# A transformer layer in fp32 on eight cores: the order of the start and of the lone key stage, block 3's base sweep on GpSimd, and the low halves of the attention's and output's weights on VectorE

## The chip, the cores and the metric

One Trainium2 chip, eight cores. Each core runs the same program on its own data; there is no traffic between the cores. The time is device microseconds of the slowest core, for one launch. Engines: TensorE (PE; PEld is its weight load), VectorE (DVE), ScalarE (ACT), GpSimd (POOL), SyncE (SP), which issues nearly all DMAs.

## What is computed

One decoder layer over 2048 tokens of width 1024, in float32, cut to what matters here:

```python
mod = silu(c) @ W_ada + b_ada            # -> shift1, scale1, gate1, shift2, scale2, gate2
h = rms_norm(x, g1) * (1 + scale1) + shift1
proj = h @ w_in                          # attention q k v, delta q k v, beta, decay, z, gates A and D
oA = sliding_window_attention(...)       # window 128, QK-norm, partial rotary, sinks
# gated delta rule, in chunks of 64 tokens:
qkv = silu(causal_conv4(dn_qkv)); q, k = l2_norm(q), l2_norm(k)
L = strict_lower(kb @ k.T * decay)       # kb = k * beta
T = inverse(I + L)                       # triangular
u, w = T @ (v * beta), T @ (kb * exp(gc))
for chunk in chunks:                     # serial
    v_new = u - w @ state
    o     = q_dec @ state + a_intra @ v_new
    state = state * chunk_decay + k_dec.T @ v_new
merged = sigmoid(gA) * (oA @ Wb[A]) + sigmoid(gD) * (oD @ Wb[D])
x = x + gate1 * (merged @ w_out)
x = x + gate2 * swiglu(rms_norm(x, g2) * (1 + scale2) + shift2)
```

## The kernel before

**Who computes what.** Each core owns 256 tokens, the last two tiles of its four blocks of 512 tokens (a tile has 128). The blocks in front are run for the delta rule's state alone. So a core does the keys, values, beta and decay of all four blocks, and the queries, the attention, the branch and output projections and the feed-forward part of its own 256 tokens.

**Matmuls in three passes.** A float32 product is made of three passes over rounded halves: hi x hi, lo x hi, hi x lo. The weights come as units of 512 KB (128 x 1024) into a ring of RING = 3 buffers, `w_raw`. ScalarE makes the high half (`high(g)`, L725), and another engine the low half as raw minus high (`low(g)`: VectorE at L1186; for the 20 units from FILL_SPLIT = G_FILL + 2 on GpSimd, L648). `weights_ready(g)` on TensorE waits for the low half. SP loads unit g + 3 into a buffer once unit g is done. The first eight units (keys and values) are made once, and their halves are stored in DRAM and loaded again for blocks 1 to 3.

**The stages, in order.**
- *Start.* SP loads c, positions, x of block 0 (2 MB) and the first four pieces of W_ada into `ada_buf` (8 MB), with w_raw 0 to 2 among and behind them, then the constants (w_ba, gains, taps, dng, snk, al, dtb). Four conditioning turns make shift1 and scale1: TensorE sums rows (L1751) into PSUM, ScalarE keeps them (`keep_rows`, L767), TensorE forms the product (L1778), VectorE adds the bias (`modulation`, L1194). Then `norm_apply(0)`: VectorE scales slice by slice (L1225), ScalarE makes the high halves (L746), VectorE the low ones (L1232). ScalarE's order is high(0), high(1), keep_rows(0 to 3), the norm's highs, then the copy of w_ba and the activations for decay and rotary angles (L774 to L779). VectorE does the four modulations, norm_apply, low(0), low(1), and then some 40 small operations on w_ba, taps and the angles (L1262 to L1298).
- *stage_a(b)*: eight units of projections to keys and values (L1809), `beta_decay` (L1827) behind the first of them, and the convolutions on VectorE and ScalarE (L1317, L794; tanh at L798). `norm_spread` (L1793) spreads the next block's norm factors over the partitions.
- *The lone key stage*, `stage_b_alone(0)`: four tiles, each with turned keys (L1881), squares (ScalarE, L880), norms, `keys_decayed` (ScalarE, L889), decay matrices (L915), grams (L1916) and `key_products` (VectorE, L1411), whose result `ck_nt` is the matrix to be inverted. Between its tiles the norm of block 1 is applied. For blocks 1 to 3 the same work is woven into other stages. Then SP gathers the 32 x 32 diagonal bases through DRAM (L545, L547).
- *The sweep.* `sweep_bases` inverts the bases of a block in 31 steps of two small operations (multiply, L460; add, L463), each after the other, with 31 to 256 elements in each of 64 partitions. For blocks 0 to 2 GpSimd does it while stage_a of the next block runs; for block 3 VectorE does it, in five pieces inside its part of the attention. `end_inverse` (L838) on ScalarE copies the result; it goes through DRAM, and matmuls put the bases together. `stages_c_b` then runs a block's four serial chunks.
- *Block 3* has, instead of another projection stage, the attention: `prepare` (norm and rotary), `max_scores`, `exponentials` (L1062), `invert_sum` on GpSimd (L676), `normalise` (L1068), `split_probs`. Twenty fill units (z and the branch gates) lie as `tick(j)` on TensorE and ScalarE between these steps. Then come the serial chunks of block 3 (`residual`, `merge_t`, `update_state`, `merge_u`) with the other ticks, then branch, output and feed-forward projections.

**What sets the order.** Each engine's program is written out by hand and runs in that order; the engines meet at semaphores. SP's one queue also serves in order: a load that waits for its buffer holds up all loads behind it. On GpSimd, `key_root`, the powers of the norms, the sweeps and its lows share one order in the same way. On ScalarE, `end_inverse(3)` stands behind exponentials(2,1) and ahead of the next unit's high and normalise(2,1).

## Time and profile before

| | before |
|---|---|
| times of three runs | 999.26, 1003.47, 1033.34 us; median 1003.47 |
| profiled execution | 1002.08 us, its span 1000.4 us on core 2 |
| spans of cores 0 to 7 | 994.6, 982.4, 1000.4, 979.7, 997.4, 980.1, 979.1, 994.5 us |
| mean granted clock of cores 0 to 7 | 0.872, 0.881, 0.865, 0.893, 0.871, 0.902, 0.900, 0.872 |
| busy on core 2 | PE 818.0 us (82%), DVE 526.4 (53%), ACT 423.9 (42%), POOL 200.5 (20%) |
| chain that ended last | PE 50%, DVE 14%, issue 9%, ACT 9%, DMA 7%, POOLq 4% |

How to read it: times are microseconds from the span's start. A row of a timeline has the start, the time busy, the engine, the line, what it writes and reads, how often, and in brackets how long the engine stood idle before it and which engine's result ended that. An x after a number counts instructions. The chain goes back from the last instruction, at each step to what released it. The granted clock is the share of full speed that TensorE was allowed.

### The profile page before, as it was taken

How to read it: one execution, taken by the hardware profiler on the slowest of the kernel's cores; microseconds unless marked ns; L12 is line 12 of the kernel's file. 1: busy time of each engine (PE TensorE's matmuls, PEld its weight loads, DVE VectorE, ACT ScalarE, POOL GpSimd, SP SyncE). 2: the span in 40 equal slices, each digit the busy share in tenths (PEclk: the TensorE clock that was granted, in tenths of full speed). 3: DMA queues.
4: the chain of work that ended last, by engine and by line, in shares of the span. 5: the costliest groups of instructions: out<-in, count | busy, mean ns of one | idle time of the engine just before them, and what ended most of it. 6: DMA issues, size and time to landing. Idle time of an engine off the chain costs nothing.

```text
span 1000.4 us, 15206 instructions; the slowest of 8 cores (979.1 to 1000.4 us)
## 1 busy us (share of the span) xinstructions
PE 818.0 (82%) x5651; PEld 701.1 (70%) x5651; DVE 526.4 (53%) x1128; ACT 423.9 (42%) x960; POOL 200.5 (20%) x255
## 2 busy tenths in 40 slices
PE   1258957985899868999788975679979799999997
PEld 0126844774576756767687764568979799999997
DVE  2036765275265663756654568812258665555554
ACT  2125647245154372533442443363334354444442
POOL 1000001483004830058100024243520000000000
PEclk9557985997589995899895987787999889999999
DMA  8807783444623536235540232133335446556552
GB/s 248 283 1 230 231 287 114 150 166 88 249 85 109 208 92 246 85 106 190 160 135 1 87 104 84 46 93 96 106 118 160 144 127 186 178 185 190 179 183 103
DMA packets 65003, 145.88 MB, mean 146 GB/s; under 512 B 31264, under 2 KB 32416, under 8 KB 62880
## 3 DMA queue, kind: packets, MB, share of 16 engines
q1 hardware_dynamic: 64352, 144.86, 45.6%
q8 instruction: 45, 0.74, 0.3%
q14 instruction: 30, 0.25, 0.1%
q10 hardware_dynamic: 576, 0.04, 0.0%
HBM read 132.29 MB, written 12.58 MB: 145 GB/s over the span
## 4 chain that ended last, share of the span: by engine, by line
PE 50%; DVE 14%; issue 9%; ACT 9%; DMA 7%; POOLq 4%; SPq 2%; DVEq 2%; POOL 1%; ACTq 0%
PE ps L1809 23%; PE ps L1925 7%; PE ps L2251 6%; DMA w_raw<-in_wstream 4%; DVE acc L1317 3%; POOLq L459 2%; POOLq L462 2%; PE ps L1765 2%; DVE tmp_c L460 2%; DMA ada_slab<-in_ada_w 1%; DVE inv_c L463 1%; PE ps L1916 1%; PE ps L1778 1%; DVE xs L1225 1%; SPq L564 1%
## 5 line engine op out<-in xcount | busy, mean ns | idle before, releaser
L1809 PE MATMUL ps<-h_hi,w_hi 128*128 128x256 f32 (+2 forms) x800 | 267.5, 334 | 23.8 <-DVE w_lo L1186 14.2
L1809 PE MATMUL ps<-h_lo,w_hi 128*128 128x256 f32 (+2 forms) x800 | 262.5, 328 | 0.0
L1809 PE MATMUL ps<-h_hi,w_lo 128*128 128x256 f32 (+2 forms) x800 | 262.1, 328 | 0.0
L1809 PEld LDWEIGHTS ps<-h_hi,w_hi 128*128 128x128 f32 x800 | 160.5, 201 | 40.0 <-DVE w_lo L1186 14.3
L725 ACT ACTIVATE w_hi<-w_raw 128x1024 fp32r<-128x1024 f32 x120 | 126.6, 1056 | 118.4 <-PE ps L1809 56.7
L1809 PEld LDWEIGHTS ps<-h_hi,w_lo 128*128 128x128 f32 x800 | 160.5, 201 | 10.8
L1809 PEld LDWEIGHTS ps<-h_lo,w_hi 128*128 128x128 f32 x800 | 160.8, 201 | 10.0
L1186 DVE TENSOR_TENSOR w_lo<-w_raw,w_hi 128x1024 fp32r<-128x1024 f32 x100 | 122.4, 1226 | 85.0 <-ACT w_hi L725 84.8
L1317 DVE SCALAR_TENSOR_TENSOR acc<-cin,taps,acc 128x512 f32<-128x512 f32 (+1 forms) x108 | 84.3, 780 | 8.0 <-ACT acc L794 2.5
L460 POOL TENSOR_TENSOR tmp_c<-nt_c,inv_c 64x31 f32<-64x31 f32 (+15 forms) x93 | 57.6, 619 | 44.5 <-DMA nt_c<-scratch_nt 31.0
L789 ACT ACTIVATE cin<-ps 128x512 f32<-128x512 f32 x32 | 19.1, 598 | 107.9 <-PE ps L1809 47.4
L463 POOL TENSOR_TENSOR inv_c<-inv_c,tmp_c 64x31 f32<-64x31 f32 (+15 forms) x93 | 60.2, 648 | 13.5 <-issue 0.4
L657 POOL TENSOR_TENSOR d_rt<-d_ss,plus_half 128x4 f32<-128x4 f32 x16 | 16.1, 1007 | 225.9 <-DVE d_ss L1398 225.9
L648 POOL TENSOR_TENSOR w_lo<-w_raw,w_hi 128x1024 fp32r<-128x1024 f32 x20 | 47.8, 2393 | 61.4 <-ACT w_hi L725 61.4
L2251 PE MATMUL ps<-hid_hi,w_hi 128*128 128x256 f32 x176 | 49.8, 283 | 0.0
L2251 PE MATMUL ps<-hid_lo,w_hi 128*128 128x256 f32 x176 | 49.8, 283 | 0.0
L2251 PE MATMUL ps<-hid_hi,w_lo 128*128 128x256 f32 x176 | 49.8, 283 | 0.0
L746 ACT ACTIVATE h_hi<-xs,mod_bm 128x256 fp32r<-128x256 f32 x64 | 28.6, 500 | 45.7 <-DVE xs L1225 45.7
L1778 PEld LDWEIGHTS ps<-of,ada_sum 128*128 128x128 f32 x96 | 15.7, 248 | 32.9 <-ACT ada_sum L767 32.8
L1778 PE MATMUL ps<-of,ada_sum 128*128 128x1 f32 x96 | 16.5, 293 | 23.5 <-ACT ada_sum L767 23.5
L653 POOL TENSOR_TENSOR n_rs<-n_ss,minus_half 128x4 f32<-128x4 f32 x4 | 4.1, 1013 | 153.8 <-DVE n_ss L1218 153.8
L1765 PE MATMUL ps<-ada_slab,cs 128*32 128x512 f32 x128 | 25.2, 771 | 11.1 <-DMA ada_slab<-in_ada_w 6.7
(307 smaller groups left out, 1498.0 us busy)
## 6 DMA issues: line engine op xcount, KB each, us to landing
w_raw<-in_wstream SPq DMA_DIRECT2D x120, 512.0 KB, 3.7
ada_slab<-in_ada_w SPq DMA_DIRECT2D x32, 512.0 KB, 4.8
w_hi<-kept_hi SPq DMA_DIRECT2D x24, 512.0 KB, 4.7
w_lo<-kept_lo SPq DMA_DIRECT2D x24, 512.0 KB, 5.9
xs<-in_x SPq DMA_DIRECT2D x8, 1024.0 KB, 10.1
ada_buf<-in_ada_w SPq DMA_DIRECT2D x8, 1024.0 KB, 23.0
xt<-in_x_tok SPq DMA_DIRECT2D x12, 512.0 KB, 5.6
kept_hi<-w_hi SPq DMA_DIRECT2D x8, 512.0 KB, 4.2
```

Source lines behind the costliest of these rows:

```text
L460: eng.tensor_tensor(step, nt_c[:, c, c + 1:BASE].unsqueeze(2).to_broadcast([NBASE * NC, n, w]), inv_c[:, c:c + 1, 0:w].to_broadcast([NBASE ...
L463: last = eng.tensor_tensor(inv_c[:, c + 1:BASE, 0:w], inv_c[:, c + 1:BASE, 0:w], step, ALU.add)
L648: pool.tensor_tensor(w_lo[g % RING][:, :], w_raw[g % RING][:, :], w_hi[g % RING][:, :].bitcast(fp32), ALU.subtract).then_inc(w_low_pool, 1)
L725: act.activation(w_hi[g % RING][:, :], w_raw[g % RING][:, :], ACT.Copy).then_inc(w_high, 1)
L746: last = act.activation(h_hi[:, k, cols], xs[:, k, cols], ACT.Identity, bias=mod_bm[:, HALVES * b + half, k:k + 1])
L1186: dve.tensor_tensor(w_lo[g % RING][:, :], w_raw[g % RING][:, :], w_hi[g % RING][:, :].bitcast(fp32), ALU.subtract).then_inc(w_low, 1)
L1317: last = dve.scalar_tensor_tensor(a, cin[n % 2][:, k:k + width], taps[:, c, k:k + 1], a, ALU.mult, ALU.add)
L1765: last = pe.matmul(bank(0)[rows, :], cs[:, k:k + 1].to_broadcast([P, 32]), ada_slab[s % 2][:, k % 2, :], start=(k < 4), stop=(k >= 4))
L1778: last = pe.matmul(place[:, k:k + 1], ada_sum[:, k * P:k * P + P], of_32[:, 0:1], start=True, stop=True)
L1809: last = pe.matmul(dst, w, (lo if part == 1 else hi)(k), start=(first and k == kk[0] and part == 0), stop=(final and k == kk[-1] and part ...
L1925: last = pe.matmul(dst[:, h, :], lhs(h), rhs(h), start=True, stop=True)
L2251: last = pe.matmul(half_bank(4 + k // 2, k % 2), w, (hid_lo if part == 1 else hid_hi)[:, i % 3, :], start=(i == 0 and part == 0 and k % 2 ...
```

## The change

1. *Start.* SP loads w_ba and the six constants ahead of ada_buf. The second half of the last piece of ada_buf gets a semaphore of its own (`ada_last`), and turn 3 waits for it only at its fifth matmul. ScalarE copies w_ba and takes the first activation before keep_rows(0), the sines after it; high(0) stands after keep_rows(1), high(1) after keep_rows(2). VectorE does the small operations first, low(0) and low(1) after modulation 1 and 2, and norm_apply last.
2. *Lone key stage.* norm_spread(1) on TensorE moves behind the grams of tile 0. Block 1's norm is applied two slices a tile (before: three ahead of the stage, then three and two). keys_decayed of these four tiles moves from ScalarE (four activations) to VectorE (one multiplication of 128 x 512); TensorE waits for the squares too.
3. *SP in blocks 0 to 2.* The stores of kept units 5 to 7 move behind the loads of the next x; slabs of W_ada now alternate with the loads of units (before: three units, then six slabs).
4. *Block 3.* GpSimd does the whole sweep, in pieces of 10, 12 and 9 steps, with the four `invert_sum` between them and the three `attention_power` ahead. All `low`s of GpSimd move to VectorE: eight in its part of the attention, two ahead of merge_t, ten in the serial chunks, one of three at the place of a drain.

```diff
@@ SP, start
+            sp.dma_start(w_ba[:, :, :], w_ba_cols).then_inc(w_ba_in, 16)
+            for dst, src in ((gains, qkg), (taps, conv_w), (dng, dn_g)):
+                sp.dma_start(dst[:], src).then_inc(consts_in, 16)
+            for dst, src in ((snk, sinks), (al, a_log), (dtb, dt_bias)):
+                sp.dma_start(dst[:, :], src.to_broadcast([P, src.shape[1]])).then_inc(consts_in, 16)
             for k in range(ADA_FIRST):
...
             load_unit(1)
             load_unit(2)
-            sp.dma_start(w_ba[:, :, :], w_ba_cols).then_inc(w_ba_in, 16)
...
@@ ACT, start
-            high(0)
-            high(1)
+            act.wait_ge(w_ba_in, 16)
+            act.activation(ba_w[:, :, 0:BA], w_ba[:, :, :], ACT.Copy).then_inc(ba_high, 1)
...
+            keep_rows(0)
             act.wait_ge(ang_done, 1)
             act.activation(sinb[:, :, :], ang_r[:, :, :], ACT.Sin)
             act.activation(cosb[:, :, :], ang[:, :, :], ACT.Sin).then_inc(early_act, 1)
+            keep_rows(1)
+            high(0)
+            keep_rows(2)
+            high(1)
+            keep_rows(3)
+            for k in range(KD):
+                norm_high(0, k)
@@ DVE, start (behind the small operations)
+            modulation(0)
+            modulation(1)
+            low(0)
+            modulation(2)
+            low(1)
+            modulation(3)
...
+            norm_apply(0, 0, KD)
@@ ACT, lone key stage
             def stage_b_alone(b):
-                norm_some(b + 1, 0)
                 for t in range(NT):
                     keys_squares(b, t)
-                    keys_decayed(b, t)
                     decays_and_values(b, t)
                     if t % 2:
                         keep_rows(ADA_FIRST + t // 2)
-                    if t < 2:
-                        norm_some(b + 1, t + 1)
+                    norm_high(b + 1, 2 * t)
+                    norm_high(b + 1, 2 * t + 1)
@@ DVE, lone key stage
+            def keys_decayed(b, t):
+                c = NT * b + t
+                dve.wait_ge(k_sq, c + 1)
+                dve.tensor_tensor(ck_kd[:, c % KEPT], m(KEYS), over_heads(g_ed[:, b, t, :]), ALU.mult).then_inc(kd_ready, 1)
...
                     keys_norms(b, t)
+                    keys_decayed(b, t)
                     key_products(b, t)
@@ SP, blocks 0 to 2
-                load_for(n + KVT)
-                load_for(n + KVT + 1)
-                load_for(n + KVT + 2)
-                for k in range(2, 2 * SLABS):
-                    load_slab(2 * SLABS * b + k)
+                if b == 0:
+                    for u in range(KVT - RING, KVT):
+                        keep_unit(u)
+                for k in range(1, SLABS):
+                    load_slab(2 * SLABS * b + 2 * k)
+                    load_slab(2 * SLABS * b + 2 * k + 1)
+                    load_for(n + KVT + k - 1)
@@ POOL, block 3
+            for t in range(NPOS):
+                attention_power(t)
+            sweep_bases(pool, NB - 1, 0, 10)
+            invert_sum(1, 0)
+            invert_sum(1, 1)
+            sweep_bases(pool, NB - 1, 10, 12)
+            invert_sum(2, 0)
+            invert_sum(2, 1)
+            sweep_bases(pool, NB - 1, 22, BASE)
@@ DVE, block 3
-                counts = (6, 0, 6, 7) if t == 1 else (6, 6, 0, 0)
+                g = FILL_SPLIT + 4 * (t - 1)
+                low(g)
                 sink_column(t)
-                sweep_bases(dve, NB - 1, swept, counts[0])
                 max_scores(t, 0)
+                low(g + 1)
                 if t == 1:
                     prepare(2)
-                sweep_bases(dve, NB - 1, swept + counts[0], counts[1])
                 max_scores(t, 1)
...
+                low(g + 2)
+                split_probs(t, 0)
+                split_probs(t, 1)
+                low(g + 3)
+            low(FILL_SPLIT + 4 * OT)
+            low(FILL_SPLIT + 4 * OT + 1)
             c = NT * (NB - 1)
             merge_t(c)
...
@@ PE, lone key stage
                 turn_values(0, t)
                 key_grams(0, t)
+                if t == 0:
+                    norm_spread(1)
```

ScalarE's program at the start, before: the squares of the norm (`n_sq`), then the first two units' high halves, then the four `keep_rows` (into `ada_sum`), then the norm's highs (`h_hi`).

```order
L734 ACTIVATE n_sq<-xs 128x512 [waits n_added] x3
L725 ACTIVATE w_hi_52<-w_raw_49 128x1024 [waits w_loaded0]
L725 ACTIVATE w_hi_53<-w_raw_50 128x1024 [waits w_loaded1]
L767 ACTIVATE ada_sum<-ps 128x512 [waits ada_rows]
L767 ACTIVATE ada_sum<-ps 128x512 [waits ada_prod,ada_rows] x3
L746 ACTIVATE h_hi<-xs,mod_bm 128x256 [waits n_scaled]
```

The same place in the changed kernel, whose line numbers are some 20 lower:

```order
L715 ACTIVATE n_sq<-xs 128x512 [waits n_added] x3
L739 ACTIVATE ba_w<-w_ba 128x8x8 [waits w_ba_in]
L741 ACT_TABLE_LOAD
L741 ACTIVATE nea<-al 128x4 [waits consts_in]
L750 ACTIVATE ada_sum<-ps 128x512 [waits ada_rows]
L754 ACT_TABLE_LOAD
L754 ACTIVATE sinb<-ang_r 128x24 [waits ang_done]
L755 ACTIVATE cosb<-ang 128x24
L750 ACTIVATE ada_sum<-ps 128x512 [waits ada_prod,ada_rows]
L706 ACTIVATE w_hi_52<-w_raw_49 128x1024 [waits w_loaded0]
L750 ACTIVATE ada_sum<-ps 128x512 [waits ada_prod,ada_rows]
L706 ACTIVATE w_hi_53<-w_raw_50 128x1024 [waits w_loaded1]
```

The first `keep_rows` stood behind both high halves and now stands behind the constants; the high halves stand between the turns.

GpSimd's program at block 3, before: the attention's norm powers (`a_rs`), `low`s of fill units (`w_lo`), and the reciprocals of `invert_sum` (`a_sm`).

```order
L671 TENSOR_TENSOR a_rs<-a_ss,minus_half 128x2 [waits at_ssq]
L671 TENSOR_TENSOR a_rs<-a_ss,minus_half 128x10 [waits at_ssq]
L648 TENSOR_TENSOR w_lo_57<-w_raw_51,w_hi_54 128x1024 [waits w_high]
L671 TENSOR_TENSOR a_rs<-a_ss,minus_half 128x10 [waits at_ssq]
L648 TENSOR_TENSOR w_lo_55<-w_raw_49,w_hi_52 128x1024 [waits w_high]
L676 TENSOR_TENSOR a_sm<-a_sm,minus_one 128x4 [waits exped] x2
```

The changed kernel, the end of the sweep's first piece and the start of its second; the sweep's first operation stands right behind the third `a_rs`.

```order
L456 TENSOR_TENSOR tmp_c<-nt_c,inv_c 64x207
L459 TENSOR_TENSOR inv_c<-inv_c,tmp_c 64x23x9
L456 TENSOR_TENSOR tmp_c<-nt_c,inv_c 64x220
L459 TENSOR_TENSOR inv_c<-inv_c,tmp_c 64x22x10
L668 TENSOR_TENSOR a_sm<-a_sm,minus_one 128x4 [waits exped] x2
L456 TENSOR_TENSOR tmp_c<-nt_c,inv_c 64x231
```

The `low`s are gone from GpSimd, and the reciprocals stand behind ten and 22 steps of the sweep.

VectorE's program in the lone key stage, before, from tile 0 to tile 1: the products `ck_nt`, block 1's norm (`xs` scaled, `h_lo`), the next tile's norms (`d_ss`).

```order
L1411 SCALAR_TENSOR_TENSOR ck_nt<-ps,g_nbr,t_dT 128x128 x3
L1225 SCALAR_TENSOR_TENSOR xs<-ps,mod_a,xs 128x512
L1225 SCALAR_TENSOR_TENSOR xs<-ps,mod_a,xs 128x512 [waits x_loaded1]
L1232 SCALAR_TENSOR_TENSOR h_lo<-xs,mod_bm,h_hi 128x256 [waits n_high]
L1232 SCALAR_TENSOR_TENSOR h_lo<-xs,mod_bm,h_hi 128x256
L1225 SCALAR_TENSOR_TENSOR xs<-ps,mod_a,xs 128x512
```

The changed kernel, tile 1, with the new multiplication into `ck_kd`:

```order
L1376 TENSOR_SCALAR d_ss<-k_len 128x4 [waits k_root,k_sq]
L1378 RECIPROCAL d_rk<-d_ss 128x4
L1380 TENSOR_TENSOR g_br<-g_b,d_rk 128x4
L1381 TENSOR_TENSOR g_nbr<-g_nb,d_rk 128x4
L1440 TENSOR_TENSOR ck_kd<-ps,g_ed 128x512 [waits k_sq]
L1389 SCALAR_TENSOR_TENSOR ck_nt<-ps,g_nbr,t_dT 128x128 [waits decays,gram]
L1389 SCALAR_TENSOR_TENSOR ck_nt<-ps,g_nbr,t_dT 128x128 x3
L1200 SCALAR_TENSOR_TENSOR xs<-ps,mod_a,xs 128x512
L1207 SCALAR_TENSOR_TENSOR h_lo<-xs,mod_bm,h_hi 128x256 [waits n_high]
```

One multiplication is added ahead of the products, and two slices of norm follow each tile's products instead of two or three after the first two tiles and three ahead of the stage.

## Rows read from the trace of the kernel before

**Rows 1.** Timeline of TensorE, 0 to 90 us; columns as told above.

```profile
63.48 1.87 PE L1778 MATMUL ps<-of,ada_sum 128*128 128x1 f32 x8 [0.72 <-ACT ada_sum L767]
79.57 0.79 PE L1809 MATMUL ps<-h_hi,w_hi 128*128 128x512 f32 x1 [14.22 <-DVE w_lo L1186]
```

**Rows 2.** Windows: length, busy time of PE, PEld, DVE, ACT, POOL; clock, DMA share, GB/s.

```profile
34.00:45.00 11.00, 0.00 (x0) 0.00 (x0) 0.00 (x0) 2.60 (x3) 0.00 (x0) 0.50 0.99 317
```

**Rows 3.** Timeline of ScalarE, 0 to 90 us.

```profile
0.78 0.41 ACTq L709 DMA_DIRECT2D cbias<-in_ada_bc  x1
...
43.42 1.06 ACT L725 ACTIVATE w_hi<-w_raw 128x1024 fp32r<-128x1024 f32 x1 [7.36 <-DMA w_raw<-in_wstream]
```

**Rows 4.** Timeline of VectorE, 0 to 92 us: first and last rows of norm_apply.

```profile
66.01 1.41 DVE L1225 SCALAR_TENSOR_TENSOR xs<-ps,mod_a,xs 128x512 f32<-128x512 f32 x2
...
77.50 0.88 DVE L1232 SCALAR_TENSOR_TENSOR h_lo<-xs,mod_bm,h_hi 128x256 fp32r<-128x256 f32 x2 [0.19 <-ACT h_hi L746]
```

**Rows 5.** The chain of waits, 85 to 180 us: start, length, what.

```profile
88.05 3.71 PE ps L1827 x16
...
140.31 2.09 PE ps L1793 x8
...
146.64 1.03 ACT junk L880 x8
147.67 1.03 ACT ck_kd L889 x4
```

**Rows 6.** Groups of VectorE by line, 595 to 650 us: busy us, mean ns; idle before.

```profile
L460 DVE TENSOR_TENSOR tmp_c<-nt_c,inv_c 64x31 f32<-64x31 f32 (+15 forms) x31 | 16.5, 533 | 2.7 <-issue 0.4
L463 DVE TENSOR_TENSOR inv_c<-inv_c,tmp_c 64x31 f32<-64x31 f32 (+15 forms) x31 | 14.6, 470 | 2.3
```

**Rows 7.** Timeline of ScalarE, 600 to 672 us.

```profile
652.17 1.92 ACT L838 ACTIVATE nt_c<-inv_c 64x1024 f32<-64x1024 f32 x1
```

**Rows 8.** Timeline of SP, 0 to 50 us: the issue of w_ba.

```profile
17.46 2.87 SPq L531 DMA_DIRECT2D w_ba<-in_w_ba  x1
```

**Rows 9.** Timeline of ScalarE, 136 to 152 us: the last tanh of block 0.

```profile
137.00 0.63 ACT L798 ACTIVATE vfeat<-acc 128x512 f32<-128x512 f32 x1 [1.47 <-DVE acc L1317]
```

**Rows 10.** Groups by line and shape, whole span: busy us, mean ns; idle before.

```profile
L1186 DVE TENSOR_TENSOR w_lo<-w_raw,w_hi 128x1024 fp32r<-128x1024 f32 x100 | 122.4, 1226 | 85.0 <-ACT w_hi L725 84.8
...
L1449 DVE TENSOR_TENSOR lc_v<-ps,g_br 128x512 f32<-128x512 f32 x12 | 8.3, 692 | 16.9 <-PE ps L1925 16.9
...
L1068 ACT ACTIVATE sc<-sc,a_sm 128x128 f32<-128x128 f32 x16 | 5.1, 390 | 4.7 <-POOL a_sm L676 4.6
L676 POOL TENSOR_TENSOR a_sm<-a_sm,minus_one 128x4 f32<-128x4 f32 x4 | 4.8, 1212 | 19.9 <-ACT sc L1062 19.9
```

**Rows 11.** Timeline of GpSimd, 184 to 235 us: the sweep of block 0.

```profile
184.22 0.43 POOL L460 TENSOR_TENSOR tmp_c<-nt_c,inv_c 64x31 f32<-64x31 f32 x1 [12.52 <-DMA nt_c<-scratch_nt]
...
186.94 0.33 POOL L460 TENSOR_TENSOR tmp_c<-nt_c,inv_c 64x87 f32<-64x87 f32 x1
187.41 0.35 POOL L463 TENSOR_TENSOR inv_c<-inv_c,tmp_c 64x87 f32<-64x87 f32 x1
...
209.15 0.63 POOL L460 TENSOR_TENSOR tmp_c<-nt_c,inv_c 64x255 f32<-64x255 f32 x1
...
232.35 0.70 POOL L463 TENSOR_TENSOR inv_c<-inv_c,tmp_c 64x31 f32<-64x31 f32 x1
```

**Rows 12.** Timeline of GpSimd, 590 to 740 us.

```profile
597.41 2.41 POOL L648 TENSOR_TENSOR w_lo<-w_raw,w_hi 128x1024 fp32r<-128x1024 f32 x1 [5.92 <-ACT w_hi L725]
604.82 1.95 POOL L671 TENSOR_TENSOR a_rs<-a_ss,minus_half 128x10 f32<-128x10 f32 x1 [5.00 <-DVE a_ss L1556]
```

**Rows 13.** Timeline of VectorE, 592 to 660 us: one sweep operation beside that `low`.

```profile
597.54 2.43 DVE L460 TENSOR_TENSOR tmp_c<-nt_c,inv_c 64x135 f32<-64x135 f32 x1
```

**Rows 14.** The gather's issues on core 2, then core 4: ns min/median/max, first and last start.

```profile
L545 SPq DMA_DIRECT2D scratch_nt<-ck_nt x16: 325/490/497, 174.3 to 584.9; - x16
L545 SPq DMA_DIRECT2D scratch_nt<-ck_nt x16: 325/490/497, 167.3 to 582.1; - x16
```

More of the change, by code:

```diff
@@ L535, in _ @@
                 sp.dma_start(dst[:, :], src.to_broadcast([P, src.shape[1]])).then_inc(consts_in, 16)
+            for k in range(ADA_FIRST):
+                for half in range(2):
+                    rows = slice(4 * half, 4 * half + 4)
+                    last_half = k == ADA_FIRST - 1 and half
+                    sp.dma_start(ada_buf[k][:, rows, :], ada_w[ADA_PIECE[k]][:, rows, :]
+                                 ).then_inc(ada_last if last_half else ada_in[k], 16)
+                if k == 2:
+                    load_unit(0)
+            load_unit(1)
+            load_unit(2)
             load_slab(0)
@@ L1656, in _ @@
                     merge_t(c + t + 1)
-                dve.drain()
+                low(g)
                 update_state(c + t)
```

102 lines of the change are left out of this document (26 added, 76 removed).

## The prediction

> **What bounds the kernel now.** I read the spans of the cores first, then the chain of waits, and then the timelines of the three stretches that the diff touches. The chain lies mostly on TensorE, but not in those stretches. In the start TensorE stands idle for 14.22 us before its first projection matmul at 79.57, released by VectorE's `low` (L1186) [rows 1]. The start has two halves. Up to 45 us the DMA engines are full: 317 GB/s and a share of 0.99 from 34 to 45 us, with no matmul at all [rows 2]; the last thing that this traffic releases is `high(1)` at 43.42, which waited 7.36 us for w_raw 1, queued behind all 8 MB of ada_buf [rows 3]. From there on it is a chain of small steps: four conditioning turns, then norm_apply (66.01 to 78.38), then two `low`s [rows 4]. In the lone key stage the chain goes through norm_spread (140.31), slices of block 1's norm and only at 146.64 into the squares of the keys [rows 5]. In the attention it goes through VectorE's 31 sweep steps (16.5 + 14.6 us busy) [rows 6] and on to ScalarE's copy of the inverses, `end_inverse` (L838), at 652.17 [rows 7].
>
> **The start.** `keep_rows(0)` no longer stands behind `high(1)`, so turns 0 to 2 run while ada_buf still lands, and only turn 3 follows w_raw 1. The constants now go ahead of ada_buf. Their bytes are 0.13 MB, at 317 GB/s [rows 2] 0.4 us. Of their seven issues that of w_ba took SP 2.87 us before [rows 8], but behind a full queue: cbias, of the shape of taps, was issued in 0.41 us into an empty one [rows 3]. Seven such are 2.9 us, during which x (2 MB, 6.6 us at 317 GB/s) keeps the engines busy. I take 0.8 us for the delay of w_raw 1. The bounds are 0.4 and, if each of the seven cost 2.87, about 13 (20 us of issues from 2.7 on, with x done by about 10). Then: landing 44.2; `high(1)` 1.06; `keep_rows(3)`, half as many columns, 0.6, to 45.9; product 1.87 [rows 1], to 47.8; and from the product's end to norm_scale the 0.66 us that lay before between 65.35 (the fourth product's end, 63.48 + 1.87) and 66.01 [rows 1, 4], to 48.4. That is 17.6 us earlier.
>
> norm_apply takes the same 12.4 us, to 60.8. `low(0)` and `low(1)` are done before modulation 3, the block of small VectorE operations on constants and angles before modulation 0, both in time in which VectorE waited for TensorE. So unit 0 now follows norm_apply slice by slice, and only the last slice's three matmuls come behind it, about 1.2 us, to 62.0, where before 24 ran from 79.57 to 88.05. beta_decay's 3.71 us [rows 5] ran at the higher clock; unit 0's 24 matmuls took 0.35 us each against 0.23 there, so at unit 0's rate it takes 1.9 more; I add 1.5 and get 67.2, against 91.76 before: **-24.5**, between -26.5 (neither delay) and -21.5 (w_ba's 2.87 us once, and the lower clock into unit 1); the 13 us case is a rival. Of the 17.6 us and the 7 us of unit 0, nothing is hidden by DMA: w_raw 3 needs only unit 0's end, as before.
>
> **The lone key stage.** The last tanh of block 0 ends at 137.63 [rows 9]; the squares began at 146.64. These 9.0 us go, because neither norm_spread nor three slices of norm stand ahead. They come back in part: norm_spread, 2.09 us of TensorE, now behind the first grams, and the slices of 142.40 to 146.64, 4.2 us, spread over four tiles on ScalarE and VectorE. keys_decayed leaves ScalarE (1.03 us a tile on the chain [rows 5]) for VectorE as one 128x512 multiply that reads PSUM; the nearest row is lc_v, 692 ns [rows 10]: 4 x (1.03 - 0.69) = 1.4 if both lie on the path. TensorE's new wait for the squares (k_sq) adds nothing: it waited for keys_decayed, which stood behind them. 9.0 - 2.1 - 4.2 + 1.4 = **-4**. Bounds: -9 if the slices hide in ScalarE's and VectorE's waits, -1 if each tile waits for its two slices. What comes next, the gather at 174.3 and block 0's sweep on GpSimd at 184.22 [rows 14, 11], shifts with it, as does stage_a(1).
>
> **SP's order** of slabs and kept units moves what already has slack: 0, with 3 us to either side. The `low`s that replace a drain in block 3's chain stand under TensorE's work: 0; without that cover 12 x 1.23 us [rows 10].
>
> **Block 3.** VectorE loses 62 operations and gains 20 `low`s, 12 of them after the attention. GpSimd gets the sweep. Its start: a_rs of tile 2 ran 604.82 to 606.77 [rows 12]; without six sweep steps and one stall ahead of it on VectorE but with two `low`s I take 605.9. Its length: in block 0 it ran from 184.22 to 233.05, 48.8 us, beside the convolutions. The same kind of operation took 0.33 us at 87 elements and 0.63 at 255, and began 0.14 us after the one before, but 0.70 at 31 elements [rows 11]. With the first two (0.175 + 0.00179 an element; 5456 elements in each half) the 62 make 30.3, the gaps 8.7: 39. Bounds 39 and 48.8; VectorE does less here than in a convolution block, so I take 43.5. Between the sweeps stand four reciprocals, 4 x 1.21 = 4.8 [rows 10], and twice invert_sum(t,1) waits until ScalarE has done normalise(t,0) and exponentials(t,1), four operations of 0.39 each [rows 10] and four of the same size: 3.1 twice. 605.9 + 43.5 + 4.8 + 6.2 = 660.4, against 652.17: +8.2. On ScalarE `high` of the next fill unit and normalise(2,1) are queued behind `end_inverse`, so TensorE has nothing to put in its place. A `low` ahead of merge_t adds about 1.2 to 1.5: **+10**, between +4 (39 us) and +16 (48.8 and the `low`). What the move takes away is worth little: a sweep operation of VectorE that met a GpSimd `low` took 2.43 us beside the 2.41 of that `low` [rows 12, 13], five such among the 62, but in the new order it is GpSimd that sets the end.
>
> A rule speaks against this part. The Trainium skill (GPSIMD Engine Reference, 4.1 Engine selection) puts elementwise work of two inputs on VectorE and calls GpSimd about twice as slow. This trace agrees: `low` takes 2.41 on GpSimd and 1.226 on VectorE [rows 12, 10], 1.97 times. By that factor on the sweep's undisturbed time on VectorE (31.1 less five stalls of 2.05) the sweep would be busy for 41 us, 50 with its gaps, and +10 would become +16. The two undisturbed rows of small tiles stand closer to VectorE than that, so I keep 43.5.
>
> **The sum.** Profiled execution: span 1000.4 on core 2, 1.7 outside it, 1002.1, against a median of 1003.5. Core 2: 1000.4 - 24.5 - 4 + 10 = 981.9. On core 4 (997.4) the gather began at 167.3 and not at 174.3 [rows 14]; if both now reach it at about 145.8, core 4 gains only 21.5 in front: 997.4 - 21.5 + 10 = 985.9, and it becomes the slowest. With 1.7: **987**.
>
> **Rivals.**
> A, as summed: 987, from 979 to 995 with the terms at their bounds. Chance 0.50, of which 0.13 below 983.4.
> B, the sweep is hidden: `end_inverse` runs no later than before, because the sweep goes at 39 us and the waits for ScalarE overlap, and the exponentials, for which the four reciprocals waited 19.9 us in all [rows 10], come earlier with no sweeps ahead of them on VectorE. 987 - 10 = 977. For it: GpSimd's two undisturbed rows. Against: 605.9 + 39 + 4.8 alone is 649.7, 2.5 us before 652.17, with no wait at all. Chance 0.20.
> C, GpSimd at block 0's rate and also held up by VectorE's eight `low`s in the attention: 605.9 + 48.8 + 4.8 + 6.2 + 8 x 0.6 = 670.5, +18.3: 996. For it: the 0.70 us for 31 elements, where the two rows would make 0.23. Chance 0.12.
> D, the start gains half: the constants' issues cost what they did, the engines idle for up to 13 us, and the start gains 12: 999. For it: 2.87 us for one issue; against it: 0.41. Chance 0.13.
> E, slower than before: each sweep operation is held up by an operation of VectorE that has two operands in SBUF, as VectorE's were by GpSimd: 62 x (0.70 - 0.23) = 29 on top of 39, with 11 us of reciprocals and waits: 605.9 + 68 + 11 = 684.9, +32.7, and 1.3 for the `low` ahead of merge_t: +34 and 1011. It decides from +26 on, where core 4's gain of 21.5 in front is used up (1003.5 - 1.7 - 997.4 + 21.5); over 2% slower needs +46. Chance 0.05, 0.03 of it over 2%. The Trainium skill (SBUF — State Buffer, Who interferes with whom) has such a rule: VectorE with two SBUF inputs and GpSimd exclude each other for a whole instruction, and whoever comes first holds it. The trace agrees for GpSimd holding VectorE (2.43 beside 2.41); of VectorE holding GpSimd it shows no such full stop.
>
> **Range and chances.** 973 to 1000 takes in A to D with their bounds and leaves out E, the lower tail of B and the upper of D, less than 2 in 10. A alone: 979 to 995. A difference of 2% is about what can be told from no change: 983.4 and 1023.5. Below 983.4 lie B (0.20) and 0.13 of A: 0.33; above 1023.5 0.03; the rest 0.64.
>
> **What would show it.** Right: unit 0's first matmul at 50 to 53, beta_decay's end near 67, `high(1)` at 44; core 2's gather at 144 to 149; sweep of block 3 on GpSimd from about 605.9 less 28.5 = 577 on, 40 to 49 us from first to last without reciprocals; ScalarE's `end_inverse` 15 to 25 us earlier in absolute time, not 28. Wrong: `high(1)` after 50 (D); `end_inverse` a full 28 us earlier (B); sweep operations of 1 us and more throughout (C, E); or stages after 670 that do not keep the shift, because DMA or the clock there gives it back.

## The result and the profile after

The changed kernel takes 993.5 us (median of 20 runs, 991.1 the lowest) against 1001.1 of the kernel before (20 runs): ratio 0.9935, 95% interval 0.9913 to 0.9957. It is 0.65% faster, some 6.5 us, where 16 were forecast. Ratios leave out the executions in which the cores of one die ran at a lower granted clock and ended later; four kernels below were first run on a chip where every execution was of this kind, and of those runs only the stage lengths of cores 0 to 3, whose clock was as elsewhere, are used.

The profiled execution is one of the longer ones: 1001.1 us, span 999.4 on core 4, while the other cores end between 965.0 and 990.1. The mean of the eight spans went from 988.5 to 982.4, 6.1 us, which agrees with the ratio. So I read the change from all eight cores. In the table a stage begins and ends with the same instructions in both kernels (their first or last rows on each core); the numbers are means over the eight cores. The first border lies 0.2 to 0.3 us ahead of the end of beta_decay's last matmul, in every kernel alike.

| stage, us | before | after | predicted |
|---|---|---|---|
| start, to the end of beta_decay of block 0 | 86.3 | 67.0 (-19.3) | -24.5 on core 2, about 7 less on core 4 |
| from there to the last product of the lone key stage | 82.4 | 83.8 (+1.4) | -4, and 0 for SP's order |
| from there to the last product of block 3 | 402.8 | 404.4 (+1.6) | 0 |
| from there to `end_inverse` of block 3 | 69.3 | 78.2 (+8.9) | +8.2 |
| from there to the last `delta_out` of the serial chunks | 86.8 | 89.3 (+2.5) | +1.5 |
| branch, output, feed-forward | 260.9 | 259.6 (-1.3) | 0 |

The page of the changed kernel (core 4), the line of its engines, the shares of its chain and one group of instructions:

```profile
PE 821.2 (82%) x5651; PEld 699.6 (70%) x5651; DVE 519.9 (52%) x1090; ACT 419.9 (42%) x944; POOL 185.0 (19%) x297
...
PE 55%; issue 11%; DVE 9%; DMA 8%; ACT 7%; POOLq 4%; SPq 2%; DVEq 2%; POOL 1%; ACTq 0%
...
L1755 PE MATMUL ps<-ada_slab,cs 128*32 128x512 f32 x128 | 27.3, 767 | 25.6 <-DMA ada_slab<-in_ada_w 23.0
```

VectorE's share of the chain fell from 14% (core 2) to 9%. The third line is that of the matmuls on the slabs of W_ada: TensorE waited 23.0 us for their loads, where the page of the kernel before had 6.7.

**The start**, on core 2. Timeline of the changed kernel, ScalarE's `high(1)` and last `keep_rows`, then TensorE's first projection matmul; they answer to [rows 1, 3]:

```profile
43.98 1.06 ACT L706 ACTIVATE w_hi<-w_raw 128x1024 fp32r<-128x1024 f32 x1 [2.50 <-DMA w_raw<-in_wstream]
...
46.79 0.60 ACT L750 ACTIVATE ada_sum<-ps 128x512 f32<-128x512 f32 x1 [1.75 <-PE ps L1741]
...
51.91 0.77 PE L1800 MATMUL ps<-h_hi,w_hi 128*128 128x512 f32 x1 [3.42 <-DVE h_lo L1207]
```

Its chain of waits, beta_decay, which answers to [rows 5]:

```profile
62.57 3.71 PE ps L1818 x16
```

`high(1)` came 0.56 us later than before, so the constants cost about what was taken (0.8). Unit 0 begins at 51.9, released slice by slice by `h_lo` and not by a `low`, and beta_decay ends at 66.3, against 91.8.

**The lone key stage**, on core 2. Timeline of the changed kernel: SP's loads of x (`xs`), stores of the kept units and loads of slabs; ScalarE's squares of tiles 0, 1, 2 (`junk`); TensorE's slab turns 0 and 1 (L1755), which take the slabs of W_ada; and, last, the gather behind the stage:

```profile
106.58 0.80 SPq L497 DMA_DIRECT2D xs<-in_x  x2
107.49 0.36 SPq L480 DMA_DIRECT2D kept_hi<-w_hi  x1
107.90 0.90 SPq L481 DMA_DIRECT2D kept_lo<-w_lo  x1
...
112.45 0.26 ACT L863 ACTIVATE junk<-ps 128x128 f32<-128x128 f32 x1
...
118.89 1.06 PE L1755 MATMUL ps<-ada_slab,cs 128*32 128x512 f32 x8
...
120.61 0.32 SPq L480 DMA_DIRECT2D kept_hi<-w_hi  x1
...
121.48 0.26 ACT L863 ACTIVATE junk<-ps 128x128 f32<-128x128 f32 x1
...
124.57 0.32 SPq L480 DMA_DIRECT2D kept_hi<-w_hi  x1
...
125.41 2.03 SPq L512 DMA_DIRECT2D ada_slab<-in_ada_w  x2
...
134.07 3.47 PE L1755 MATMUL ps<-ada_slab,cs 128*32 128x512 f32 x8 [11.40 <-DMA ada_slab<-in_ada_w]
...
139.68 0.25 ACT L863 ACTIVATE junk<-ps 128x128 f32<-128x128 f32 x1
...
150.50 3.01 SPq L543 DMA_DIRECT2D scratch_nt<-ck_nt  x4
```

The kernel before, core 2: SP's slabs, slab turn 1, and the squares of tiles 1 and 2.

```profile
146.53 22.75 SPq L516 DMA_DIRECT2D ada_slab<-in_ada_w  x6
...
154.78 1.94 PE L1765 MATMUL ps<-ada_slab,cs 128*32 128x512 f32 x8
...
154.99 0.25 ACT L880 ACTIVATE junk<-ps 128x128 f32<-128x128 f32 x1
...
161.71 0.26 ACT L880 ACTIVATE junk<-ps 128x128 f32<-128x128 f32 x1
```

The squares of tile 0 begin right behind the last tanh, 9 us sooner after it than before, as predicted. Then it stops: from tile 1's squares to tile 2's it takes 18.2 us (before 6.7), since TensorE waits 11.40 us for slab 2. SP issued that slab at 125.41 only, 18.8 us after x and 5.5 us after turn 0 was done with its buffer (118.89 + 1.06), because three pairs of stores stand between. Each pair waits until the one ahead has landed, and the first lands behind x's 2 MB. The chain of waits names these very landings:

```profile
107.90 12.70 DMA kept_lo<-w_lo
...
120.97 3.58 DMA kept_lo<-w_lo
...
125.41 8.62 DMA ada_slab<-in_ada_w
```

The windows of this core (columns as in [rows 2]) show that the DMA engines had had time for the stores before x:

```profile
92.00:106.00 14.00, 14.00 (x66) 11.48 (x65) 10.88 (x23) 9.74 (x18) 0.00 (x0) 1.00 0.11 36
106.00:125.00 19.00, 9.80 (x55) 7.04 (x53) 12.92 (x35) 10.92 (x42) 2.99 (x3) 0.82 0.70 222
125.00:134.00 9.00, 0.00 (x0) 0.00 (x0) 2.38 (x6) 0.13 (x1) 0.00 (x0) 0.50 0.91 217
```

From 92 to 106 they moved 36 GB/s; from 125 to 134 TensorE did nothing. The wait in this slab turn is between 6.7 and 12.4 us on the eight cores; before, it was at most 2.4.

**Block 3**, on core 2. Timeline of the changed kernel: GpSimd's last attention_power, first and last operation of the sweep, reciprocals, and `end_inverse`; they answer to [rows 7, 12]:

```profile
579.60 1.96 POOL L663 TENSOR_TENSOR a_rs<-a_ss,minus_half 128x10 f32<-128x10 f32 x1 [12.24 <-DVE a_ss L1539]
581.71 0.79 POOL L456 TENSOR_TENSOR tmp_c<-nt_c,inv_c 64x31 f32<-64x31 f32 x1 [0.16 <-issue]
...
594.78 1.01 POOL L668 TENSOR_TENSOR a_sm<-a_sm,minus_one 128x4 f32<-128x4 f32 x1
598.72 1.01 POOL L668 TENSOR_TENSOR a_sm<-a_sm,minus_one 128x4 f32<-128x4 f32 x1 [2.93 <-ACT sc L1037]
...
636.33 0.24 POOL L459 TENSOR_TENSOR inv_c<-inv_c,tmp_c 64x31 f32<-64x31 f32 x1
636.61 1.94 ACT L821 ACTIVATE nt_c<-inv_c 64x1024 f32<-64x1024 f32 x1 [11.13 <-POOL inv_c L459]
```

Groups of GpSimd by line, 575 to 640 us, columns as in [rows 6]:

```profile
L459 POOL TENSOR_TENSOR inv_c<-inv_c,tmp_c 64x31 f32<-64x31 f32 (+15 forms) x31 | 18.1, 585 | 4.4
L456 POOL TENSOR_TENSOR tmp_c<-nt_c,inv_c 64x31 f32<-64x31 f32 (+15 forms) x31 | 17.9, 578 | 4.7 <-issue 0.9
L668 POOL TENSOR_TENSOR a_sm<-a_sm,minus_one 128x4 f32<-128x4 f32 x4 | 4.0, 1009 | 5.9 <-ACT sc L1037 5.9
```

The sweep with its gaps takes 18.1 + 17.9 + 4.4 + 4.7 = 45.1 us (43.5 predicted), the reciprocals 4.0 (4.8), the two waits for ScalarE 5.9 (6.2). The sweep begins 23.2 us after block 3's last product (mean of the cores), where it was 12.3; GpSimd waits 12.24 us for attention_power(2) in this time, and ScalarE then waits for GpSimd.

### The profile page after: what moved, and what is told of

Read it like the earlier page. It is cut to its first block, busy times and chain, and to the rows that moved or that the text cites. A ratio compares the mean times of both kernels' runs of the same rounds, so it can differ in the third digit from the quotient of the medians.

```text
span 999.4 us, 15211 instructions; the slowest of 8 cores (965.0 to 999.4 us)
## 1 busy us (share of the span) xinstructions
PE 821.2 (82%) x5651; PEld 699.6 (70%) x5651; DVE 519.9 (52%) x1090; ACT 419.9 (42%) x944; POOL 185.0 (19%) x297
## 4 chain that ended last, share of the span: by engine, by line
PE 55%; issue 11%; DVE 9%; DMA 8%; ACT 7%; POOLq 4%; SPq 2%; DVEq 2%; POOL 1%; ACTq 0%
PE ps L1800 26%; PE ps L1916 7%; PE ps L2244 6%; DMA ada_slab<-in_ada_w 3%; DVE acc L1295 3%; PE ps L1755 2%; POOLq L455 2%; POOLq L458 2%; DMA kept_lo<-w_lo 2%; PE ps L1769 2%; PE ps L1818 1%; DMA ada_buf<-in_ada_w 1%; PE ps L1741 1%; SPq L562 1%; PE ps L1907 1%
## 5 line engine op out<-in xcount | busy, mean ns | idle before, releaser
L1161 DVE TENSOR_TENSOR w_lo<-w_raw,w_hi 128x1024 fp32r<-128x1024 f32 x120 | 147.0, 1226 | 144.8 <-ACT w_hi L706 144.7
L459 POOL TENSOR_TENSOR inv_c<-inv_c,tmp_c 64x31 f32<-64x31 f32 (+15 forms) x124 | 78.6, 634 | 17.9 <-issue 0.4
L456 POOL TENSOR_TENSOR tmp_c<-nt_c,inv_c 64x31 f32<-64x31 f32 (+15 forms) x124 | 72.4, 584 | 49.9 <-DMA nt_c<-scratch_nt 31.7
L1755 PE MATMUL ps<-ada_slab,cs 128*32 128x512 f32 x128 | 27.3, 767 | 25.6 <-DMA ada_slab<-in_ada_w 23.0
L1207 DVE SCALAR_TENSOR_TENSOR h_lo<-xs,mod_bm,h_hi 128x256 fp32r<-128x256 f32 x64 | 27.8, 476 | 15.3 <-ACT h_hi L727 15.3
L2132 PE MATMUL ps<-ident,sc 128*128 128x128 f32 x16 | 3.9, 394 | 37.2 <-ACT sc L1043 37.2
L2244 PEld LDWEIGHTS ps<-hid_hi,w_hi 128*128 128x128 f32 x176 | 33.8, 192 | 0.0
L2244 PEld LDWEIGHTS ps<-hid_lo,w_hi 128*128 128x128 f32 x176 | 33.8, 192 | 0.0
## 6 DMA issues: line engine op xcount, KB each, us to landing
xs<-in_x SPq DMA_DIRECT2D x8, 1024.0 KB, 10.2
```

The source lines that it names most:

```text
L456: eng.tensor_tensor(step, nt_c[:, c, c + 1:BASE].unsqueeze(2).to_broadcast([NBASE * NC, n, w]), inv_c[:, c:c + 1, 0:w].to_broadcast([NBASE ...
L459: last = eng.tensor_tensor(inv_c[:, c + 1:BASE, 0:w], inv_c[:, c + 1:BASE, 0:w], step, ALU.add)
L1161: dve.tensor_tensor(w_lo[g % RING][:, :], w_raw[g % RING][:, :], w_hi[g % RING][:, :].bitcast(fp32), ALU.subtract).then_inc(w_low, 1)
L1207: last = dve.scalar_tensor_tensor(h_lo[:, k, cols], xs[:, k, cols], mod_bm[:, HALVES * b + half, k:k + 1], h_hi[:, k, cols].bitcast(fp32), ...
L1755: last = pe.matmul(bank(0)[rows, :], cs[:, k:k + 1].to_broadcast([P, 32]), ada_slab[s % 2][:, k % 2, :], start=(k < 4), stop=(k >= 4))
L2244: last = pe.matmul(half_bank(4 + k // 2, k % 2), w, (hid_lo if part == 1 else hid_hi)[:, i % 3, :], start=(i == 0 and part == 0 and k % 2 ...
```

## The experiments

Theory 1: the start gained what each core had to gain; the key stage's gain was eaten by SP's stores behind x; and block 3 costs 10 to 11. Theory 2: the parts cost what the diff suggests or nothing, and an earlier start is given back later by DMA. Each kernel below computes the whole layer. Stage lengths are means over the eight cores as above.

**The stores of units 5 to 7 ahead of x again**, everything else as changed:

```diff
                 if b == NB - 1:
                     break
+                if b == 0:
+                    for u in range(KVT - RING, KVT):
+                        keep_unit(u)
...
                 load_x(b + 1, 4, 8)
-                if b == 0:
-                    for u in range(KVT - RING, KVT):
-                        keep_unit(u)
```

> The changed kernel, but SP stores the kept units 5 to 7 ahead of the loads of block 1's x again; slabs and unit loads still alternate. Theory 1 (the stores, one behind the other and behind x, hold back slabs 2 and 3, for which TensorE waits 7 to 12 us in tile 1 of the lone key stage on every core): that wait falls under 3 us, the stage from beta_decay of block 0 to the gather takes 72 to 75 us on core 2 in place of 84.5, and the time is about 10 us below the changed kernel's, near 983, ratio to before 0.982 to 0.986. Theory 2 (the early start leaves the same DMA work in less time, so the slabs are late whatever their order): the wait stays at 7 us or more and the time within 3 us of 993.

984.6 us, ratio 0.9857 (0.9840 to 0.9875): 9 us below the changed kernel, 8 by the ratios. The key stage takes 76.5 us in place of 83.8. Its timeline on core 2, SP's stores, x and slabs, and TensorE's slab turn 1:

```profile
91.22 0.37 SPq L480 DMA_DIRECT2D kept_hi<-w_hi  x1
...
97.46 0.32 SPq L480 DMA_DIRECT2D kept_hi<-w_hi  x1
...
101.40 0.32 SPq L480 DMA_DIRECT2D kept_hi<-w_hi  x1
...
106.75 0.81 SPq L497 DMA_DIRECT2D xs<-in_x  x2
120.02 0.80 SPq L512 DMA_DIRECT2D ada_slab<-in_ada_w  x2
...
126.57 3.18 PE L1755 MATMUL ps<-ada_slab,cs 128*32 128x512 f32 x8 [3.86 <-DMA ada_slab<-in_ada_w]
```

x is loaded at the same time as before the edit, the stores fit into the idle time of the DMA engines, and the slab wait falls to 1.0 to 4.1 us: over 3 us on four cores, which was not expected, and the stage is 76.7 us on core 2 where 72 to 75 were, but the time came out as Theory 1 had it. Slabs are now issued as soon as turn 0 is done with their buffers.

**Block 3 undone, and block 3 alone** (the GpSimd and VectorE parts of the change, and which engine a low half is awaited from):

> The changed kernel with block 3 of the kernel before: sweep on VectorE, 20 low halves on GpSimd. Theory 1 (GpSimd's sweep sets block 3's end): from the last product of block 3 to the copy of its inverses 69 to 70 us as before, in place of 78.3, and the time 9 to 11 below the changed kernel's, near 983. Theory 2 (block 3 costs nothing, what is missing is lost by the early start later on, in blocks 1 and 2): within 3 us of 993.

> The kernel before with block 3 of the changed kernel alone. Theory 1: 9 to 11 us slower than before, ratio 1.009 to 1.011, the sweep beginning some 23 us after the last product in place of 12. Theory 2: within 3 us of before.

Without it 980.1 us, ratio 0.9813 (0.9780 to 0.9846); alone 1011.7, ratio 1.0119 (1.0095 to 1.0144). From block 3's last product to the end 427.2 with the change, 428 with it alone, 417.0 before: it costs 10 to 11 us wherever it stands, and adds up. Alone it is a little more than the ratio of 1.009 to 1.011 expected. The first of the two still waits 6 to 11 us for slab 2, much as the changed one.

**The start alone:**

> The kernel before with the new order of the start alone (constants first, turns ahead of the high halves, norm_apply last). Theory 1: beta_decay of block 0 ends at 65 to 69 on all cores, 16 to 25 earlier than before, and most of it is kept: 16 to 20 us faster, ratio 0.980 to 0.984. Theory 2 (an early start is given back by loads that are late in blocks 0 to 2): under 12 us faster, ratio above 0.988, with TensorE's waits for slabs and kept units up by as much.

980.9 us, ratio 0.9809 (0.9786 to 0.9832). beta_decay ends at 66.7 (86.3 before), and the 19.6 us are kept to the end: the mean span falls by 22.1. Nothing is given back later. So the start alone does as much as start, key stage and SP's order together (0.9813 above).

**SP's order and the key stage, each without the other.** What is open after this is whether the stores behind x cost by themselves.

> The kernel before with SP's new order in blocks 0 to 2 alone. Theory 1 (the stores behind x hold back slabs 2 and 3 by themselves): they are issued some 18 us after x, and tile 1 of the key stage waits for them a few us even without the early start: 2 to 6 us slower, ratio 1.002 to 1.006. Theory 2 (before the start and the key stage moved there was slack for it, as the prediction said): within 1 us, no wait of over 3 us at slab turn 1.

> Start and SP's new order, with the lone key stage and block 3 of before. Theory 1a (it is the key stage, whose tile 1 comes 9 us earlier after block 0, that uses up the slack): the stage from beta_decay to the last product is 82 to 83 us as with the start alone, time 979 to 983. Theory 1b (the stores hold the slabs back whatever the key stage): 2 to 6 us slower than the start alone, 983 to 987.

> The kernel before with the new lone key stage alone, SP as before. Theory 1 (the key stage is worth what it showed with the stores ahead): 4 to 6 us faster, ratio 0.994 to 0.996, the stage from beta_decay of block 0 to its last product 76 to 79 us in place of 82.4. Rival (it needs the alternating slabs): under 2 us faster, with waits for slabs at turn 1.

On cores 0 to 3 the key stage takes 83.5 us with SP's order alone (82.5 before on these cores), 82.9 with the start too, and 79.0 with the new key stage under the old order. So the first, 1.0 us, is close to Theory 2, but not its waits: at slab turn 1 they were 2.7 to 6.5, 1.3 to 5.0 and 4.0 to 6.6 us. Waits there do not tell what a stage loses, since the old key stage has slack for them.

> Start and SP's new order, key stage and block 3 of before, on another chip. Theory 1a (the slack was there and the new key stage used it up): stage from beta_decay to the last product 82 to 83.5 us, time 979 to 982, ratio within 0.002 of the start alone (0.981). Theory 1b (the stores cost by themselves): 85 us or more and 984 or more.

> The new key stage alone with SP's old order, on another chip. Theory 1: 4 to 6 us faster than before, ratio 0.994 to 0.996, the stage 76 to 79 us. Rival (without the alternating slabs it gains nothing): ratio above 0.998.

On another chip: start and SP's order 981.1 us, ratio 0.9826 (0.9800 to 0.9852), the stage 83.2 us, as with the start alone (0.9809, 82.8). The new key stage alone, with SP's old order: ratio 0.9969 (0.9953 to 0.9985), the stage 78.4. A gain of 4.0 us in the stage and some 3 in the time, which is less than the 4 to 6 expected. TensorE's slab turn 1 in the first of them, core 2, timeline:

```profile
128.64 3.22 PE L1773 MATMUL ps<-ada_slab,cs 128*32 128x512 f32 x8 [3.20 <-DMA ada_slab<-in_ada_w]
```

With the old key stage the turn comes later, and the wait for the same slab is 3.20 us in place of 11.40. So SP's order as a whole costs 0.1 to 1.0 us of this stage with the old key stage, and 5.0 with the new one (83.8 against 78.8 with the whole old order, next): each of the two edits is harmless or good alone, and together they lose what the second gains. The stores behind x without the alternation were not run with the old key stage, nor were the two edits together without the early start.

**SP's whole old order** under the changed start, key stage and block 3 (three units ahead of six slabs, stores ahead of x):

> The changed kernel with the whole of SP's old order in blocks 0 to 2: stores ahead of x, three units ahead of six slabs. Theory 1 (the stores alone are late): as stores_first, 982 to 987. Rival (the alternation of slabs and units is worth something of its own): 3 us or more slower than stores_first, 988 or more.

986.9 us, ratio 0.9863 (0.9842 to 0.9884), between the two expectations. The key stage takes 78.8 us against 76.5 with alternating slabs and stores ahead, so the alternation may be worth some 2 us, and part of what the stores lose may be hidden by it wherever the two stand together; the intervals of the times overlap, and this stays open.

**All but block 3, stores ahead of x:**

> Start and lone key stage of the changed kernel, the stores of units 5 to 7 ahead of x, block 3 of the kernel before. If the parts add up: 984.6 less the 10.9 that block 3 costs (mean over the cores from the last product of block 3 to the end), about 974, ratio 0.973 to 0.976. Rival (what the front gains is lost again where block 3 waits for something else, such as its weights or slabs): 980 or more, as with the changed stores.

974.3 us, ratio 0.9739 (0.9712 to 0.9765). The parts add up.

**What of block 3 costs.** First, the sweep on GpSimd as changed, but started as soon as its data is there (stores ahead of x as above):

```diff
-            for t in range(NPOS):
-                attention_power(t)
-            sweep_bases(pool, NB - 1, 0, 10)
-            invert_sum(1, 0)
-            invert_sum(1, 1)
-            sweep_bases(pool, NB - 1, 10, 12)
-            invert_sum(2, 0)
-            invert_sum(2, 1)
-            sweep_bases(pool, NB - 1, 22, BASE)
+            attention_power(0)
+            attention_power(1)
+            sweep_bases(pool, NB - 1, 0, 7)
+            attention_power(2)
+            invert_sum(1, 0)
+            sweep_bases(pool, NB - 1, 7, 4)
+            invert_sum(1, 1)
+            sweep_bases(pool, NB - 1, 11, 11)
+            invert_sum(2, 0)
+            sweep_bases(pool, NB - 1, 22, 3)
+            invert_sum(2, 1)
+            sweep_bases(pool, NB - 1, 25, BASE)
```

> As stores_first, but GpSimd sweeps seven steps ahead of attention_power(2), four between invert_sum(1,0) and (1,1), three between (2,0) and (2,1). Theory 1 (the sweep on GpSimd is late because it starts 11 us after its data, and by the two waits of 3 us): the sweep starts 12 us after block 3's last product in place of 23 and the copy of the inverses 66 to 70 after it in place of 78; 9 to 13 us faster than stores_first, 972 to 976. Theory 2 (GpSimd is too slow for the sweep wherever it starts, or VectorE's operations hold it up more): under 5 us faster, 980 or more.

973.9 us, ratio 0.9722 (0.9705 to 0.9738), against 984.6 and 0.9857 with only the stores moved. Its timeline of GpSimd on core 2, the first operation of the sweep, attention_power(2), invert_sum(1,0) and (1,1), and the last operation, then ScalarE's `end_inverse`:

```profile
546.46 0.79 POOL L456 TENSOR_TENSOR tmp_c<-nt_c,inv_c 64x31 f32<-64x31 f32 x1 [0.16 <-issue]
...
558.72 1.96 POOL L663 TENSOR_TENSOR a_rs<-a_ss,minus_half 128x10 f32<-128x10 f32 x1 [2.85 <-DVE a_ss L1542]
560.66 1.00 POOL L668 TENSOR_TENSOR a_sm<-a_sm,minus_one 128x4 f32<-128x4 f32 x1
...
569.21 1.01 POOL L668 TENSOR_TENSOR a_sm<-a_sm,minus_one 128x4 f32<-128x4 f32 x1 [1.01 <-ACT sc L1040]
...
602.35 0.24 POOL L459 TENSOR_TENSOR inv_c<-inv_c,tmp_c 64x31 f32<-64x31 f32 x1
602.62 1.94 ACT L824 ACTIVATE nt_c<-inv_c 64x1024 f32<-64x1024 f32 x1 [8.19 <-POOL inv_c L459]
```

Seven steps fill the time in which GpSimd waited 12.24 us. The sweep begins 9.2 us after the last product (12 were expected, 23.2 in the changed kernel) and takes about as long from first to last as there (56 us against 55), and `end_inverse`, the last line, comes 65.5 us after the last product: 12.5 less than with the late start, and 3.8 less than with the sweep on VectorE in the kernel before (69.3). So GpSimd is not too slow for the sweep; it was started too late. The serial chunks behind it take 89.8 us, 3.0 more than before, so that block 3 as a whole is no shorter than in the kernel before.

Second, the sweep on VectorE again, with the low halves on VectorE as well. VectorE's loop, against the kernel with the stores ahead (GpSimd keeps the powers and reciprocals alone):

```diff
+                counts = (6, 0, 6, 7) if t == 1 else (6, 6, 0, 0)
...
-                low(g)
                 sink_column(t)
+                low(g)
+                sweep_bases(dve, NB - 1, swept, counts[0])
                 max_scores(t, 0)
...
                 low(g + 3)
+                sweep_bases(dve, NB - 1, swept + sum(counts[0:3]), counts[3])
+                swept += sum(counts)
```

> As stores_first, but the sweep is back on VectorE in the pieces of the kernel before, with the 20 low halves on VectorE too and none on GpSimd. Theory 1 (the sweep's place is the cost, not the lows): five stalls of 2 us beside GpSimd go, eight lows of 1.23 us come, so block 3 is as long as before within 3 us: about 974, within 3 of front_stores_first. Theory 2 (the lows on VectorE cost by themselves): 979 or more.

975.5 us, ratio 0.9734 (0.9711 to 0.9756), within 1.2 of the kernel with block 3 of before: Theory 1. Groups of VectorE, 540 to 620 us on core 2, as in [rows 6]:

```profile
L459 DVE TENSOR_TENSOR inv_c<-inv_c,tmp_c 64x31 f32<-64x31 f32 (+15 forms) x31 | 10.4, 335 | 2.7 <-issue 0.4
L456 DVE TENSOR_TENSOR tmp_c<-nt_c,inv_c 64x31 f32<-64x31 f32 (+15 forms) x31 | 10.4, 334 | 2.4
```

The sweep takes 20.8 us of VectorE where it took 31.1 beside GpSimd's lows, and `end_inverse` comes 66.1 us after the last product, only 0.6 later than with the early sweep on GpSimd. So most of the 3.8 us came from taking GpSimd's lows away, not from the engine of the sweep. ScalarE then did not wait for the sweep, which was done at 603.60: `end_inverse` followed the exponentials of tile 2, for which ScalarE had waited 2.66 us for VectorE's maxima (`a_mx`).

```profile
606.86 1.92 ACT L817 ACTIVATE nt_c<-inv_c 64x1024 f32<-64x1024 f32 x1
```

But the serial chunks take 89.6 us in place of 86.8.

Third, the early sweep with the last twelve low halves, those behind the attention, on GpSimd again:

> As early_sweep, but the twelve low halves behind the attention are on GpSimd again, with the drain ahead of update_state. Theory 1 (the lows on VectorE cost the 2.5 to 3 us by which the serial chunks of block 3 are longer, 89.4 to 89.8 in place of 86.8): 2 to 4 us faster than early_sweep, 970 to 972. Rival (that difference comes from the sweep's end, and the chunks wait for the inverses): within 1 us of early_sweep, 973 to 975.

> The early sweep on GpSimd with the last twelve low halves on GpSimd, on another chip. Theory 1 (the lows on VectorE lengthen the serial chunks): ratio 0.968 to 0.971, 970 to 972. Rival (no difference): 0.972 to 0.974.

On cores 0 to 3 of the first runs the serial chunks take 87.6 us (89.5 with the lows on VectorE); on the other chip, all cores, 85.0 against 89.8. There the time is 968.5 us, ratio 0.9704 (0.9679 to 0.9729): the fastest version, 30 us below the kernel before and 2.3% of its time below the changed one. The interval overlaps that of the early sweep alone, so the gain is told by the stage and not by the time. So the lows on VectorE cost 2 to 5 us in the serial chunks, where the prediction hid them; the two ahead of merge_t and the ten in the chunks were moved together and are not told apart.

## Why the prediction missed

**The step that failed** is the one on SP's order: "SP's order of slabs and kept units moves what already has slack: 0, with 3 us to either side." The slack was read from the kernel before, where TensorE came to slab turn 1 17 us after the last tanh (154.78 against 137.63) and found its slab landed. In the changed kernel it comes there 10 us after it (134.07 - 11.40, against 112.5), and three pairs of stores, each behind the one before and all behind 2 MB of x, stand ahead of the slab. In place of 0 this edit measured 83.8 - 76.5 = 7.3 us; SP's order as a whole, with what the alternation may give back, 83.8 - 78.8 = 5.0. That the loss needs the new key stage was shown for SP's order as a whole: with the old key stage it costs 0.1 to 1.0 us in that stage, and the new key stage with SP's old order gains 4.0. Of the signs that were to show the prediction right, the gather on core 2 at 144 to 149 is the one that failed, at 150.50.

With this one edit undone the time is 984.6, against 987 predicted. In the ratio that is 14.3 us, where the prediction, from the 1001.1 of 20 runs and not from the 1003.5 of three, had 14.1. That it comes so close is in part luck, since the sum went by two single cores, as the next paragraph shows.

**The start** was right in its working: -25.5 us on core 2 for -24.5 predicted, with 0.56 us of delay by the constants for 0.8, and -16.9 on core 4, where 7 less than on core 2 had been read from the gather. What was wrong is to take these two gains for the cores' own; the mean is 19.3. The windows of the kernel before show what differs, core 4 first, then core 2:

```profile
54.00:60.00 6.00, 4.52 (x40) 2.35 (x32) 0.50 (x3) 1.20 (x2) 0.00 (x0) 0.99 0.01 3
...
54.00:60.00 6.00, 5.28 (x32) 2.22 (x27) 0.50 (x3) 0.60 (x1) 0.00 (x0) 0.50 0.01 3
```

The granted clock was 0.99 of 2.4 GHz on core 4 in the last conditioning turns and 0.50, the level of 1.2 GHz, on core 2, so core 2 was later when they ended. Which cores are late changes with the execution: in that of block 3 alone, with the same start, beta_decay ends at 82.7 on core 2 and at 90.5 on core 0. Before the change the first projection matmul lay between 71.9 and 79.6 on the eight cores; after it, between 51.1 and 54.5. Core 4 did become the slowest in the profiled execution, as the sum had it, but by luck: over the executions of either kernel each of the eight cores is the slowest in some. It was 12.7 us early at block 0's last product, since its key stage became 4.1 us longer in place of 4 shorter, and only 7.3 at block 3's, where core 2 was 23.8 and 24.5 early. What it lost between was not followed further; over the eight cores it is 1.6, and in the kernel before this stretch takes from 395 to 413 us on the eight cores.

**The lone key stage**: -4 predicted; with slabs in time it gains 82.4 - 76.5 = 5.9, with SP's old order 4.0. Inside the range, but not in the changed kernel, for the reason above.

**Block 3**: +10 predicted, +10.2 in the changed kernel from the last product to the end, and 1.2% of the time in the kernel that has it alone. The working was close in its parts (45.1, 4.0 and 5.9 us for 43.5, 4.8 and 6.2). What it took for the cause was wrong in one point: it weighed how slow GpSimd is. The term that decided was the start, 605.9 in the prediction, 11 us after VectorE's sweep began, which stood in the sum without being named. The `low`s in the serial chunks, put at 0 under TensorE's work, were not free: the chunks took 2.5 us more, where 1.5 had been put for the `low` ahead of merge_t, and they gave back 2 to 5 when the twelve lows went. Rival C's 996 lies nearest to 993.5, but by luck: its sweep was to take 48.8 us and took 45.1, its eight held-up operations were four on core 2, and it had no loss at SP. E did not come.

The Trainium skill (GPSIMD Engine Reference, 4.1 Engine selection) gives two-input elementwise work to VectorE and calls GpSimd about twice as slow. The trace agrees in direction: 36.0 us busy on GpSimd, four held-up operations included, against 20.8 on VectorE, 1.7 times. Even so the two orders are level in `end_inverse`, 65.5 us after the last product with the sweep on GpSimd and 66.1 on VectorE, once the sweep starts with its data and GpSimd's lows are gone from beside it.

Of the rivals, B (977) and D (999) are excluded by the traces: `end_inverse` came 8.9 us later after the last product, not equally late, and `high(1)` at 43.98. That a part of the change could be eaten by another part of the change was no rival.

## What to carry to other kernels

When an edit brings a stage forward, list what that stage consumes and ask for each item when its transfer is issued in the new order: slack read from the old trace belongs to the old stage. Stores that wait for each other's landing belong where the DMA engines are idle, not between a large load and the next load that is needed. When a serial sweep moves to a slower engine, first look for what stands ahead of it in that engine's order: here the sweep began 14 us later than it could, and beginning it in time gave back 12.5 us, though each of its operations still took 1.7 times as long as on VectorE. A gain read on one core of one execution is not that core's: average over cores before a sum goes by the slowest.
